# Layer 0's pooling groups in falling width, later sums for the second tile, gated add's copies dealt out, and a second buffer for G

**Trace summary.** One profiled execution on the slowest core, in us unless ns is written; L12 is line 12 of the kernel. 1 busy time (PEld: TensorE's weight loads), 2 busy tenths in 40 slices (PEclk: granted clock), 3 DMA queues, 4 the chain that ended last, 5 costly groups with the idle time before them and its releaser, 6 DMA issues.

```text
span 1257.8 us, 21952 instructions; the slowest of 8 cores (1242.1 to 1257.8 us)
## 1 busy us (share of the span) xinstructions
PE 1098.7 (87%) x5888; PEld 449.4 (36%) x5888; DVE 938.0 (75%) x1208; ACT 883.6 (70%) x1215; POOL 177.2 (14%) x217
## 2 busy tenths in 40 slices
PE   1979889988987999989989989989889887898998
PEld 0324334333333343343343343343343342233443
DVE  0567776522452799999999999999999998996332
ACT  2424232336454989999989989989989988886332
POOL 1015455343510000000000000000000000000335
PEclk9979999998877889999999999999999998898999
DMA  9996667620001000000000000000000001800223
GB/s 177 238 202 158 151 160 163 134 63 9 1 1 34 9 10 18 9 10 17 10 10 18 18 1 18 18 2 17 18 10 10 2 1 28 133 1 13 81 77 125
DMA packets 66758, 68.36 MB, mean 54 GB/s; under 512 B 38608, under 2 KB 54992, under 8 KB 65232
## 3 DMA queue, kind: packets, MB, share of 16 engines
q1 hardware_dynamic: 63472, 50.35, 15.2%
q0 software_dynamic: 2736, 16.25, 7.9%
q10 hardware_dynamic: 432, 0.35, 0.1%
HBM read 66.41 MB, written 16.78 MB: 66 GB/s over the span
## 4 chain that ended last, share of the span: by engine, by line
PE 49%; ACT 16%; DVE 14%; issue 14%; DMA 4%; POOL 1%; DVEq 1%; ACTq 1%; POOLq 0%; SPq 0%
PE ps L496 8%; PE ps L522 7%; ACT E L794 6%; PE ps L450 6%; PE ps L570 5%; PE ps L585 4%; PE ps L610 4%; PE ps L556 4%; PE ps L476 3%; ACT spb L801 3%; DVE ab L1033 3%; PE ps L574 3%; ACT lnv L779 3%; DVE sAB L919 2%; DMA Win<-a_w_in 2%
## 5 line engine op out<-in xcount | busy, mean ns | idle before, releaser
L794 ACT ACTIVATE E<-ps 128x1024 f32<-128x1024 f32 (+1 forms) x320 | 306.4, 958 | 17.0 <-PE ps L574 12.9
L1027 DVE SCALAR_TENSOR_TENSOR ab<-E,gb 128x1024 bf16<-128x1024 f32 (+1 forms) x160 | 178.4, 1115 | 23.7 <-ACT gb L809 19.8
L1017 DVE SCALAR_TENSOR_TENSOR E<-E,U 128x1024 f32<-128x1024 f32 (+1 forms) x160 | 178.7, 1117 | 19.1 <-ACT E L794 5.8
L1033 DVE TENSOR_TENSOR ab<-E,gb 128x1024 bf16<-128x1024 f32 (+1 forms) x160 | 177.6, 1110 | 0.0
L809 ACT ACTIVATE gb<-ps 128x1024 f32<-128x1024 f32 (+1 forms) x160 | 152.6, 954 | 21.6 <-DVE ab L1033 14.0
L801 ACT ACTIVATE spb<-E 128x1024 bf16<-128x1024 f32 (+1 forms) x160 | 159.3, 995 | 12.0 <-DVE E L1017 11.3
L570 PE MATMUL ps<-QT,KT 64*128 64x512 bf16 (+1 forms) x640 | 121.9, 372 | 43.8 <-ACT E L794 36.6
L610 PE MATMUL ps<-ab,Vt 128*64 128x512 bf16 (+1 forms) x704 | 126.7, 372 | 2.7 <-DVE ab L1027 2.1
L450 PE MATMUL ps<-xh,Win 128*128 128x512 bf16 x512 | 121.1, 392 | 6.1 <-DVE xh L893 5.2
L585 PE MATMUL ps<-spb,cstb 128*128 128x256 bf16 (+1 forms) x384 | 90.9, 333 | 32.1 <-ACT spb L801 29.4
L1011 DVE TENSOR_SCALAR U<-E 128x1024 f32<-128x1024 f32 (+1 forms) x160 | 101.5, 634 | 4.1 <-ACT E L794 4.1
(11 more groups left out here) (94 smaller groups left out, 1516.2 us busy)
## 6 DMA issues: line engine op xcount, KB each, us to landing
wst<-w_kv SPq DMA_DIRECT2D x64, 128.0 KB, 3.4
wst<-b_w_in SPq DMA_DIRECT2D x64, 128.0 KB, 3.4
outT<-xT_sb SPq DMA_DIRECT2D x32, 256.0 KB, 2.5
xT_sb<-xT SPq DMA_DIRECT2D x3, 2048.0 KB, 24.4
Win<-a_w_in POOLq DMA_DIRECT2D x4, 1024.0 KB, 31.1
xT_sb<-xT SPq DMA_DIRECT2D x4, 512.0 KB, 14.6
Wout<-a_w_out POOLq DMA_DIRECT2D x1, 2048.0 KB, 65.3
Wgate<-ple_gate_w POOLq DMA_DIRECT2D x1, 2048.0 KB, 83.7
```

The lines of the kernel that those rows point to most:

```text
L794: e.activation(out=dst[:, :, lo:TT], in_=ps[:, 0:2, lo:TT], func=AF.Exp).then_inc(a_e, 1)
L1017: e.scalar_tensor_tensor(E1[n % 2][:, :, lo:TT], E1[n % 2][:, :, lo:TT], 1.0, U0[:, :, lo:TT], ALU.add, ALU.mult).then_inc(v_p, 1)
L1027: e.scalar_tensor_tensor(ab[1][:, :, lo:TT], E1[n % 2][:, :, lo:TT], -1.0, gb[:, :, lo:TT], ALU.add, ALU.mult).then_inc(v_as, 1)
L1033: e.tensor_tensor(ab[0][:, :, lo:TT], E0[n % 3][:, :, lo:TT], gb[:, :, lo:TT], ALU.mult).then_inc(v_ae, 1)
```

**Starting point.**

| | us |
|---|---|
| time, median of 3 (lowest to highest) | 1253.85 (1253.05 to 1321.51) |
| the profiled execution's own time | 1258.81 |
| its span on the slowest core | 1257.8 |
| busy: TensorE, VectorE, ScalarE, GpSimd | 1098.7, 938.0, 883.6, 177.2 |
| chain that ended last, share by engine | PE 49%, ACT 16%, DVE 14%, issue 14%, DMA 4% |

**Task.**

```python
def pool_mixer(h, w_in, w_group, scale, w_out):          # layer 0
    u, z = jnp.split(h @ w_in, 2, axis=-1)               # u in 4 groups of 256 channels
    for g, w in enumerate((2, 4, 8, 16)):                # trailing means over w frames
        means.append((cs[:, :, g] - lo) / cnt)
    pooled = jnp.stack(means, axis=2) - u
    mixed = jnp.einsum('bsgc,gcd->bsgd', pooled, w_group).reshape(B, S, D_MODEL) * scale
    return (mixed * jax.nn.silu(z)) @ w_out
...
# layer 1: stick-breaking attention, 16 heads of 64
log_keep = where(mask, log_sigmoid(-logits), 0)
later = cumsum(log_keep, reverse=True) - log_keep
a = where(mask, exp(log_sigmoid(logits) + later), 0);  o = a @ v
...
# after either layer, the gated add
x = x + (p[i] @ ple_w[i]) * jax.nn.sigmoid(x @ ple_gate_w[i])
```

**Change tried.**

- Layer 0's groups run in the order of widths 16, 8, 4, 2 instead of 2, 4, 8, 16; the weights are permuted on the host to match.
- In tile 0, the squares and sums of tile 1's norm stand beside groups 2 and 3 instead of 0 to 2 (ScalarE) and 0 and 1 (TensorE).
- In the gated add, the copies of tiles 2 and 3 stand one by one behind the sigmoids of the tile before them, instead of eight in a row a tile earlier.
- Odd steps write G into a second place: the last chunk of `y1` until step 130, then the space of two weight slots. ScalarE's G waits for the readers of two steps before, not one. Three waits that guard the shared space are added (a projection of z, the first G's, layer 1's first copies).
- VectorE normalises the last tile for layer 1 in pairs beside projections 4 to 7, not all before projection 3; attention's first logits wait for 14 projections instead of 16.

```diff
-POOL_W = (2, 4, 8, 16)
+GROUPS = (3, 2, 1, 0)
+POOL_W = (16, 8, 4, 2)
...
+G_MOVE = (NC_ - 2) * NS + 10
...
+    gb_y = sb("gb_y", [128, 2, TT], F32, [at_y7])
+    gb_w = sb("gb_w", [128, 2, TT], F32, [at_wsl])
+    def gbuf(n):
+        if n % 2 == 0:
+            return gb
+        return gb_y if n < G_MOVE else gb_w
...
# TensorE, layer 0
-                if g < 2 and tt + 1 < NTT:
-                    pe_rms(e, tt + 1, 4 * g, 7)
-                    pe_rms(e, tt + 1, 4 * g + 1, 7)
+                h = g - 2 if tt == 0 else g
+                if 0 <= h < 2 and tt + 1 < NTT:
+                    pe_rms(e, tt + 1, 4 * h, 7)
+                    pe_rms(e, tt + 1, 4 * h + 1, 7)
                 pe_group(e, tt, g)
...
-        e.wait_ge(v_f, 16)
+        e.wait_ge(v_f, 14)
         pe_qk(e, 0, 0)
...
# ScalarE, layer 0 and gated add
-                if more and g < 3:
-                    for c in ((0, 1), (2, 3, 4, 5), (6, 7))[g]:
+                for c in ((), (), (0, 1), (2, 3, 4, 5, 6, 7))[g] if tt == 0 else ((0, 1), (2, 3, 4, 5), (6, 7), ())[g]:
+                    if more:
                         act_sq(e, tt + 1, c)
-                if more and g == 2:
+                if more and g == (3 if tt == 0 else 2):
                     act_rstd(e, tt + 1, 7)
...
                 act_sg(e, 0, tt, n)
+                if 1 <= tt < NTT - 1:
+                    act_copy(e, 0, tt + 1, n)
             if tt >= 1:
                 act_rstd(e, NTT + tt - 1, 7)
-            if tt + 2 < NTT:
-                act_copy(e, 0, tt + 2)
...
# ScalarE, G
-        if n >= 1:
-            e.wait_ge(v_as, n)
-            e.wait_ge(v_ae, n)
-        e.activation(out=gb[:, :, lo:TT], in_=ps[:, 2:4, lo:TT], func=AF.Exp, scale=-1.0).then_inc(a_g, 1)
+        if n >= 2:
+            e.wait_ge(v_as, n - 1)
+            e.wait_ge(v_ae, n - 1)
...
+        e.activation(out=gbuf(n)[:, :, lo:TT], in_=ps[:, 2:4, lo:TT], func=AF.Exp, scale=-1.0).then_inc(a_g, 1)
...
# VectorE, before attention
         for t in range(16):
-            if t == 3:
-                for c in range(NC_):
-                    dve_xh1(e, 3, c)
+            if 4 <= t < 8:
+                dve_xh1(e, 3, 2 * t - 8)
+                dve_xh1(e, 3, 2 * t - 7)
```

More of the change, by code:

```diff
@@ L184, in build_program @@
     Vt2 = [sb(f"Vt{i}", [128, 16, 128], BF16, a1) for i in range(2)]
+    at_y7 = a1[0] + (NC_ - 1) * S * 2
     y1 = sb("y1", [128, NC_, S], BF16, a1)
@@ L365, in pe_program @@
                     pe_out0(e, tt - 1, OUT0[g][0])
-                if g < 2 and tt + 1 < NTT:
-                    pe_rms(e, tt + 1, 4 * g + 2, 7)
-                    pe_rms(e, tt + 1, 4 * g + 3, 7)
+                if 0 <= h < 2 and tt + 1 < NTT:
+                    pe_rms(e, tt + 1, 4 * h + 2, 7)
+                    pe_rms(e, tt + 1, 4 * h + 3, 7)
                 if tt > 0:
@@ L582, in pe_tri @@
             e.wait_ge(a_g, n)
+        else:
+            e.wait_ge(v_f, 16)
         for h in range(2):
@@ L626, in act_program @@
                 act_front(e, tt, g)
-                if more and g < 3:
-                    for c in ((0, 1), (2, 3, 4, 5), (6, 7))[g]:
+                for c in ((), (), (0, 1), (2, 3, 4, 5, 6, 7))[g] if tt == 0 else ((0, 1), (2, 3, 4, 5), (6, 7), ())[g]:
+                    if more:
                         act_sq(e, tt + 1, c)
-                if more and g == 2:
+                if more and g == (3 if tt == 0 else 2):
                     act_rstd(e, tt + 1, 7)
-        act_copy(e, 0, 0)
-        act_copy(e, 0, 1)
+        for tt in (0, 1):
+            for c in range(NC_):
+                act_copy(e, 0, tt, c)
         for tt in range(NTT):
@@ L672, in act_program @@
                 act_pass2(e, t)
-        act_copy(e, 1, 0)
-        act_copy(e, 1, 1)
+        for tt in (0, 1):
+            for c in range(NC_):
+                act_copy(e, 1, tt, c)
         for tt in range(NTT):
@@ L677, in act_program @@
                 act_sg(e, 1, tt, n)
-            if tt + 2 < NTT:
-                act_copy(e, 1, tt + 2)
+                if 1 <= tt < NTT - 1:
+                    act_copy(e, 1, tt + 1, n)
     def act_sq(e, k, c):
@@ L717, in act_front, with act_copy @@
             e.activation(out=sz[g % 2][:, cl, :], in_=ps[:, (k + 1) % 4, :], func=AF.Silu).then_inc(a_uz, 1)
-    def act_copy(e, layer, tt):
-        if tt >= 2:
+    def act_copy(e, layer, tt, c):
+        if c > 0:
+            pass
+        elif tt >= 2:
             e.wait_ge(p_ple, 64 * layer + 16 * (tt - 1))
@@ L728, in act_copy @@
             e.wait_ge(p_qk, 2 * NT)
-        for c in range(NC_):
[L730 to L734, removed]
+            e.wait_ge(v_ae, NT)
+        if layer == 0:
+            e.wait_ge(v_om, om_at['o', tt, c] + 1)
+        else:
+            e.wait_ge(v_o1, NC_ * tt + c + 1)
+        e.activation(out=PL[layer]['x1b'][tt % 2][c], in_=xap(c, tt), func=AF.Copy).then_inc(a_x1b, 1)
     def act_sg(e, layer, tt, n):
@@ L805, in act_g @@
         e.wait_ge(p_cum, n + 1)
-        if n >= 1:
-            e.wait_ge(v_as, n)
-            e.wait_ge(v_ae, n)
-        e.activation(out=gb[:, :, lo:TT], in_=ps[:, 2:4, lo:TT], func=AF.Exp, scale=-1.0).then_inc(a_g, 1)
+        if n >= 2:
+            e.wait_ge(v_as, n - 1)
+            e.wait_ge(v_ae, n - 1)
+        if n == 1:
+            e.wait_ge(g_xadd, 32)
+        if n == G_MOVE + 1:
+            e.wait_ge(p_f, ready(NC_ - 1, 'q'))
+        e.activation(out=gbuf(n)[:, :, lo:TT], in_=ps[:, 2:4, lo:TT], func=AF.Exp, scale=-1.0).then_inc(a_g, 1)
     def dve_program():
@@ L997, in dve_take @@
                 e.wait_ge(g_xadd, 32)
+            if c == NC_ - 1:
+                e.wait_ge(v_ae, G_MOVE)
             e.tensor_tensor(y1[:, c, cols], ps[:, b, :], lnv[a % 2][:], ALU.mult).then_inc(v_f, 1)
@@ L1026, in dve_as @@
             e.wait_ge(p_avs, n)
-        e.scalar_tensor_tensor(ab[1][:, :, lo:TT], E1[n % 2][:, :, lo:TT], -1.0, gb[:, :, lo:TT], ALU.add, ALU.mult).then_inc(v_as, 1)
+        e.scalar_tensor_tensor(ab[1][:, :, lo:TT], E1[n % 2][:, :, lo:TT], -1.0, gbuf(n)[:, :, lo:TT], ALU.add, ALU.mult).then_inc(v_as, 1)
     def dve_ae(e, n):
@@ L1032, in dve_ae @@
             e.wait_ge(p_ave, n)
-        e.tensor_tensor(ab[0][:, :, lo:TT], E0[n % 3][:, :, lo:TT], gb[:, :, lo:TT], ALU.mult).then_inc(v_ae, 1)
+        e.tensor_tensor(ab[0][:, :, lo:TT], E0[n % 3][:, :, lo:TT], gbuf(n)[:, :, lo:TT], ALU.mult).then_inc(v_ae, 1)
     def dve_y1(e, n):
@@ L1084, in prep_inputs @@
     vecs[:, V_ANORM:V_ANORM + 8] = col(a_norm[0])
-    vecs[:, V_ASCALE:V_ASCALE + 8] = col(a_scale[0])
+    vecs[:, V_ASCALE:V_ASCALE + 8] = col(f(a_scale[0]).reshape(4, 256)[GROUPS, :].reshape(D))
     vecs[:, V_KVN:V_KVN + 8] = col(kv_norm)
@@ L1095, in prep_inputs @@
         "rc": _CONSTS[1],
-        "a_w_in": np.ascontiguousarray(f(a_w_in[0]).reshape(NC_, 128, 2, 4, 256).transpose(3, 1, 0, 2, 4)),
-        "a_w_group": rows(f(a_w_group[0]).reshape(D, 256)),
-        "a_w_out": rows(a_w_out[0]),
+        "a_w_in": np.ascontiguousarray(f(a_w_in[0]).reshape(NC_, 128, 2, 4, 256)[:, :, :, GROUPS, :].transpose(3, 1, 0, 2, 4)),
+        "a_w_group": rows(f(a_w_group[0])[GROUPS, :, :].reshape(D, 256)),
+        "a_w_out": rows(f(a_w_out[0]).reshape(4, 256, D)[GROUPS, :, :].reshape(D, D)),
         "w_kv": f(w_kv),
```

**Effect.** Change in run time: -1.4%.

The kernel after takes 1236.24 us (median of 4 runs, 1235.27 to 1304.7), the kernel before 1254.03 us beside it (1253.05 to 1321.51): ratio 0.9858, 95% interval 0.9839 to 0.9878, so 17.8 us less. The highest run of each kernel lies over 5% above its others, in a slower state, and the ratio leaves both out.

A forecast was written before the change was run, and what follows sets the result against it. The prediction took the long attention loop to keep ScalarE and VectorE at 95% each, coupled through one G buffer. Its terms, 15 + 3.5 + 6 = 24.5 us, from 1253.85 gave 1229 us, range 1214 to 1245.

The forecast's parts named there:

- The copies: Gated add and layer 1: dealing out two blocks of eight ScalarE copies keeps 5 us, gives 1.5 back, 3.5 us net.
- The falling order and the later sums: Layer 0: width 2 last leaves VectorE about 6 us less per tile end; with tile 1's sums moved later, 15 us gained.
- 4 us at tile 0: Layer 0's first tile: 4 us gained, where sums placed later also free the evictions.
- 4 us from the last tile: End of layer 0's last tile: 4 us gained from less VectorE work with width 2 last.
- 3.5 us from each of two transitions: Layer 0, between tiles: 3.5 us gained twice, from about 6 us less VectorE work, part held by projection and normalisation.
- The second G: Attention loop: removes ScalarE's 12.1 us of waits for G's last reader and some of VectorE's 18.8 us; 6 us gained.
- The way to slower: Denser TensorE draws a 0.82 clock stretch elsewhere and wide first groups stall output projections: about 1265 us; slower 0.04.

**Why the prediction was right in its total and wrong in its terms.**

- **The main cause.** With the gated add's copies dealt out alone, the kernel took 1244.11 us against 1252.48 us beside it, 9.0 us less: half of the 17.8 us. Layer 0's gated add fell from 90.0 us (88.8 on the six cores with an undisturbed clock) to 79.6 us, and layer 1's end grew by about 2 us, from 114.2 to 116.5. A block of eight copies held ScalarE for 4.25 us ahead of a square that TensorE waited for. On one core, TensorE's waits in that stretch fell from 12.2 to 5.8 us, and its granted clock rose from 0.94 to 1.00.
- **The copies were under-sized.** The step was to keep 5 us of two blocks of 8.5 us in all and give 1.5 us back in layer 1, 3.5 us net; it measured 9.0 us net. The blocks' own length was taken for their price. TensorE's two waits behind them were 3.40 and 5.82 us. The longer one also held the load of the Ln table (1.28 us) and the norm's factors ahead of the copies, so dealing the copies out could not remove all of it; but behind such a wait TensorE ran at half clock for a time (granted clock 0.50): two matmuls took 1.06 us instead of 0.59, and its busy time in the stretch was 77.36 us instead of 75.14. That second price was not in the sum. The loss in layer 1 was sized well: TensorE waits there for the last copy behind the last sigmoid, 1.5 us on one core, as forecast.
- **A page that bears on it.** The Trainium skill (ScalarE: Activation LUTs, "What ACT_TABLE_LOAD costs") gives about 1283 ns for the load and about 1380 ns of drain at each switch of sets. The trace agrees on the load, 1.28 us; the next activation starts 0.02 us behind it (298.41 + 1.28 and 299.71), so the drain is not shown here.
- **The falling order and the later sums were over-sized.** The prediction gave them 15 us: 4 us at tile 0, 3.5 us at each of two transitions between tiles and 4 us from the last tile. The order alone measured 6.8 us, the sums alone 2.0 us (0.6 to 3.3). In the whole change the steps were 4.3 us at tile 0, as forecast, then 1.1 and 1.0 us at the two transitions and 0.8 us in the last tile, each uncertain by about 1 us. The failing steps are "3.5 us from each of two transitions" and "4 us from the last tile". Width 16 first made the gate product of group 0 stand behind the sums of group 1 on VectorE, and TensorE's second output projection waited for it, 2.78 us in tile 2 and 3.06 us in the last tile on the slowest core. On five of the 8 cores the matmuls behind the wait in tile 2 also ran at the lower clock for a time (3.18 us for eight instead of 1.89). The prediction named this wait at 2 us and took the gain to outweigh it. With the gate product put ahead of those sums the time from tile 2's projections to tile 3's fell from 53.2 to 51.0 us, and 1.78 us of wait came back one group later. A smaller error went the same way: with width 2 last, 6 of 8 additions go, and at 0.71 to 0.82 us each that is some 5 us less of VectorE, not "about 6".
- **The second G was over-sized.** The step was 6 us, from 12.1 us of waits for G's last reader. With the second buffer alone the kernel took 1250.63 us against 1251.71, 1.0 us less (-0.1 to 2.1). ScalarE's wait for the reader fell from 12.6 us to nothing; its wait for VectorE's product before the log rose from 7.7 to 13.5 us (16.0 in the whole change). ScalarE and VectorE feed each other in every step: ScalarE needs VectorE's product for the log, VectorE needs ScalarE's G for the weights. The second buffer cuts one edge of that ring, and the ring then closes over the other. The prediction saw that both engines were 95% busy and still granted half of the wait. Within the whole change the buffer may be worth more: with one G put back, and all else kept, the kernel was 3.5 us slower against its own baseline (0 to some 7), so 6 us are ruled out for the buffer alone only.
- **The sum.** Copies 9.0, order 6.8, sums 2.0 and G 1.0 us make 18.8 us, close to the 17.8 us of the whole; 15, 3.5 and 6 made 24.5. Two terms too high and one too low left the total 7 us off and inside the range of 1214 to 1245 us; that the errors went opposite ways is luck. The ratio of 0.9858 is within 2%, which the prediction gave 0.48. One part was never run alone, the last tile's norm in pairs with attention's first logits two projections earlier. The traces show no gain from it: the first logits come 49.0 us behind the first projection for layer 1 instead of 51.6, but the third pair of logits follows 7.0 us behind them instead of 3.9.
- **The way to slower** that was named was a lower granted clock together with output projections that stall. The stall came, 2.4 to 3.0 us in tile 2. The clock did not: 0.97 after over 340 to 500 us, and the 0.82 before was that of two cores in one run. Short stretches at the lower clock stayed in layer 0.

**What to carry to other kernels.**

In this kernel a block of short operations on an engine that works in order cost what the engine behind it waited, and what TensorE's clock cost after that wait, not the sum of its durations; look for such blocks and deal them out behind work that is due anyway. A wait between two engines that feed each other in both directions is worth what the ring leaves once that edge is cut: before adding a buffer, list the other waits of the same two engines. When a long piece is moved from a stage's end to its start, look for what stands behind it in program order there.

**What the runs showed of the hardware that was not expected.**

- A wait of 2.78 us in TensorE was followed by eight matmuls in 3.18 us instead of 1.89 (granted clock 0.57), one of 5.82 us by a sum in 0.58 us instead of 0.38 (0.50). But the length of the wait alone does not tell: in the kernel after, the same wait of 2.67 us on another core, and in the kernel before one of 3.12 us, left the granted clock at 1.00. The Trainium skill (TensorE: Matmul & The Clock Gate, "What's actually happening") says that the clock follows how busy TensorE has been recently; the rows with a fall agree, and no run here shows what kept the clock up behind the other two waits.
- GpSimd's weight scaling, fed by the DMA, is close to setting the next limit. On the profiled core of the kernel after, GpSimd's first add of the gated add comes only when that scaling is done, and the chain up to there is made of weight loads:

```profile
255.31 3.66 DMA wst<-b_w_in
259.63 1.28 POOL xT_sb L361
```

Core 2 is in the same state. The medians over the cores are 251.5 us for the end of the scaling and 255.1 us for the first add, so by an estimate from these two numbers layer 0 can gain some 4 us more before this decides on most cores.
